# Another order of the attention work between the gate tiles, with units that share a bank visited together

## What was changed

TensorE's order inside a step changes from transposes, value products, scores to value products, scores, transposes. Of the dilated attention, units 6 and 7 are visited together in step 7. Of the stick-breaking attention, pairs begin with unit 4 and not 8: units 4 to 11 alternate between block 2 (384 columns) and block 0 (128 columns), which share a bank of 512 columns, and units 12 to 15 are block 1 in two pairs. Blocks 3, 2 and 1 now put their results in bank 6, block 0 in bank 7, with new waits for bank 6 ahead of units 4 and 12. The parts left out below are the same substitutions in the other functions (column offsets, waits for both units of a visit).

```diff
+        def dil_step(u, lag):
+
+            v = u - lag
+            if v < 6:
+                return [v] if v >= 0 else []
+            return [6, 7] if v == 7 else []
+
+        def dil_visited(u):
+
+            return 8 if u >= 6 else u + 1
+
+        def dil_column(u):
+
+            return 256 if u == 7 else 0
+
...
         def sb_unit(w):
 
-            n, hp = 3 - w // 4, w % 4
+            if 4 <= w < 12:
+                n, hp = 2 - w % 2 * 2, w // 2 - 2
+            else:
+                n, hp = 3 if w < 4 else 1, w % 4
             return n, hp, P * (n + 1)
 
         def pair(buf, nk):
             return buf[:, 0:2 * nk].rearrange("p (a b) -> p a b", a=2)
 
-        SB_DOUBLE = 8
+        SB_DOUBLE, SB_BLOCKS, SB_ENDS = 4, (3, 2, 1, 0), (4, 12, 16, 16)
 
         def sb_step(i, lag):
 
@@ -677,14 +695,18 @@
         def sb_columns(w):
 
             nk = sb_unit(w)[2]
-            at = nk * (w % 2) if w >= SB_DOUBLE else 0
+            at = sb_unit(w - 1)[2] if w >= SB_DOUBLE and w % 2 else 0
             return slice(at, at + nk)
 
         def rest(w, nk, shift=0):
             return Cs[w % 2][:, :, 512 - nk + shift:512 + shift]
 
+        def sb_blocks_done(i):
+
+            return {7: [0], 15: [1], 19: [2, 3]}[i] if i in (7, 15, 19) else []
+
         def ob_bank(n):
-            return 7 - n % 2
+            return 6 if n >= 1 else 7
...
             def ob_hi_copy(k):
-                n = 3 - k
-                act.wait_ge(sb_pv, 4 * k + 4)
+                n = SB_BLOCKS[k]
+                act.wait_ge(sb_pv, SB_ENDS[k])
...
             def ob_lo(k):
-                n = 3 - k
+                n = SB_BLOCKS[k]
                 dve.wait_ge(ob_hi, k + 1)
...
-                if i >= 7 and (i - 7) % 4 == 0:
-                    ob_lo((i - 7) // 4)
+                for k in sb_blocks_done(i):
+                    ob_lo(k)
...
             def dil_scores(u):
                 n, jp, nb, w, c1 = dil_unit(u)
-                if u >= 1:
+                at = dil_column(u)
+                if 1 <= u < 7:
                     pe.wait_ge(logits_done, 3 * u)
-                else:
+                elif u == 0:
                     pe.wait_ge(near_lo, 4)
...
             pe.wait_ge(late_scaled, 2)
             for u in range(DIL_STEPS):
                 full_slab(T_GATE_A + u, Ah, Al, 0, ONE)
-                if 0 <= u - 2 < 8:
-                    dil_turn(u - 2)
                 if u % 2 == 0 and 0 <= u - 4 < 8:
                     dil_pv(u - 4)
                     dil_pv(u - 3)
-                if u < 8:
-                    dil_scores(u)
+                for v in dil_step(u, 0):
+                    dil_scores(v)
+                for v in dil_step(u, 2):
+                    dil_turn(v)
...
                 pe.wait_ge(sb_pt_copied, w + 1)
                 if w == 0:
                     pe.wait_ge(evac_done, T_GATE_B)
-                if hp == 0 and w >= 8:
-                    pe.wait_ge(ob_ready, w // 4 - 1)
+                if w == 4:
+                    pe.wait_ge(ob_ready, 1)
+                elif w == 12:
+                    pe.wait_ge(ob_ready, 2)
...
                     full_slab(T_UP_A + i - 16, Bh, Bl, 0, ONE)
-                for w in sb_step(i, 2):
-                    sb_turn(w)
                 if i % 2 == 0 and 0 <= i - 4 < 16:
                     sb_pv_mm(i - 4)
                     sb_pv_mm(i - 3)
                 for w in sb_step(i, 0):
                     sb_scores_mm(w)
+                for w in sb_step(i, 2):
+                    sb_turn(w)
```

More of the change, by code:

```diff
@@ L1325, in dil_copy @@
                 n, _, _, _, c1 = dil_unit(u)
-                ncol = c1 + (P if n < 2 else 2 * P)
-                act.wait_ge(pt_psum, u + 1)
+                ncol, at = c1 + (P if n < 2 else 2 * P), dil_column(u)
+                act.wait_ge(pt_psum, dil_visited(u))
                 if u >= 2:
                     act.wait_ge(pv_done, u - 1)
-                act.activation(PT[u % 2][:, :, 0:ncol], ps[:, 4:6, 0:ncol], ACT.Copy).then_inc(pt_copied, 1)
+                act.activation(PT[u % 2][:, :, 0:ncol], ps[:, 4:6, at:at + ncol], ACT.Copy).then_inc(pt_copied, 1)
             def dil_scale(u):
@@ L1351, in _ @@
                     convert(T_GATE_A + u + 1)
-                if 0 <= u - 3 < 8:
-                    dil_copy(u - 3)
-                if 0 <= u - 2 < 8:
-                    dil_scale(u - 2)
-                if 0 <= u - 1 < 8:
-                    dil_exp(u - 1)
+                for v in dil_step(u, 3):
+                    dil_copy(v)
+                for v in dil_step(u, 2):
+                    dil_scale(v)
+                for v in dil_step(u, 1):
+                    dil_exp(v)
                 if u >= 5 and u % 2 == 1:
@@ L1406, in _ @@
                     sb_sigmoids(w)
-                if i >= 7 and (i - 7) % 4 == 0:
-                    ob_hi_copy((i - 7) // 4)
+                for k in sb_blocks_done(i):
+                    ob_hi_copy(k)
                 if i % 2 == 0 and 2 <= i <= 16:
@@ L2075, in dil_softmax @@
                 n, jp, nb, w, c1 = dil_unit(u)
-                lg, ncol = Lg[u % 2], c1 + 2 * w
-                dve.wait_ge(scores_done, u + 1)
+                lg, ncol, at = Lg[u % 2], c1 + 2 * w, dil_column(u)
+                dve.wait_ge(scores_done, dil_visited(u))
                 if u >= 2:
@@ L2081, in dil_softmax @@
                     dve.scalar_tensor_tensor(out=lg[:, b, 0:c1], in0=D0[:, 256 - c1:256],
-                                             scalar=8.0 * SLOPES[2 * jp + b], in1=ps[:, 2 + b, 0:c1],
+                                             scalar=8.0 * SLOPES[2 * jp + b], in1=ps[:, 2 + b, at:at + c1],
                                              op0=ALU.mult, op1=ALU.add).then_inc(logits_done, 1)
                 dve.tensor_tensor(lg[:, :, c1:ncol].rearrange("p b (g x) -> p b g x", g=2),
-                                  ps[:, 2:4, c1:ncol].rearrange("p b (g x) -> p b g x", g=2),
+                                  ps[:, 2:4, at + c1:at + ncol].rearrange("p b (g x) -> p b g x", g=2),
                                   D12[:, 2 * jp:2 * jp + 2, :, P - w:P], ALU.add).then_inc(logits_done, 1)
@@ L2113, in _ @@
             for u in range(DIL_STEPS):
-                if 0 <= u - 2 < 8:
-                    dil_norm(u - 2)
+                for v in dil_step(u, 2):
+                    dil_norm(v)
                 if u > 8:
@@ L2119, in _ @@
                     scaled(T_GATE_A + u - 1, GA[:, u - 1, :], ONE)
-                if 0 <= u - 1 < 8:
-                    dil_softmax(u - 1)
+                for v in dil_step(u, 1):
+                    dil_softmax(v)
                 convert(T_GATE_A + u + 1)
@@ L2811, in dil_scores @@
                         rows = slice(DH * b, DH * b + DH)
-                        pe.matmul(ps[:, 2 + b, 0:c1], q[rows, n * P:(n + 1) * P],
+                        pe.matmul(ps[:, 2 + b, at:at + c1], q[rows, n * P:(n + 1) * P],
                                   k[rows, (n + 1 - nb) * P:(n + 1) * P], start=(i == 0), stop=(i == 2))
                 for g in (1, 2):
-                    i, col = 2 * g + jp, c1 + (g - 1) * w
+                    i, col = 2 * g + jp, at + c1 + (g - 1) * w
                     for c in range(4):
@@ L2825, in dil_turn @@
                 n, jp, nb, w, c1 = dil_unit(u)
-                lg = Lg[u % 2]
+                lg, at = Lg[u % 2], dil_column(u)
                 pe.wait_ge(p_norm, 2 * u + 2)
@@ L2833, in dil_turn @@
                     for i in range(nb):
-                        pe.transpose(ps[:, 4 + b, i * P:(i + 1) * P], lg[:, b, i * P:(i + 1) * P], ident[:, :])
+                        pe.transpose(ps[:, 4 + b, at + i * P:at + (i + 1) * P], lg[:, b, i * P:(i + 1) * P], ident[:, :])
                 for b in range(2):
                     if n < 2:
-                        mm = pe.transpose(ps[0:2 * w, 4 + b, c1:c1 + P], lg[:, b, c1:c1 + 2 * w], ident[:, :])
+                        mm = pe.transpose(ps[0:2 * w, 4 + b, at + c1:at + c1 + P], lg[:, b, c1:c1 + 2 * w], ident[:, :])
                         continue
```

## The computation

```python
o_a = dilated_attention(heads_a(q_a), heads_a(k_a), heads_a(v_a))          # 12 heads, softmax with ALiBi
o_b = stick_breaking_attention(heads_b(q_b), heads_b(k_b), heads_b(v_b))   # 8 heads of 64
g_a = jax.nn.sigmoid(gl_a + bg_a)
g_b = jax.nn.sigmoid(gl_b + bg_b)
merged = g_a * (o_a @ w_up_dil[layer]) + g_b * (o_b @ w_up_sb[layer])
x = x + merged @ w_out[layer]
...
# stick breaking, one block of 128 queries:
z = jnp.einsum('bhqd,bhkd->bhqk', q_blk, kt).astype(jnp.float32) * scale
log_one_minus = jnp.where(causal, jax.nn.log_sigmoid(-z), 0.0)
suffix = lax.cumsum(log_one_minus, axis=3, reverse=True) - log_one_minus
a = jnp.where(causal, jnp.exp(jax.nn.log_sigmoid(z) + suffix), 0.0)
return jnp.einsum('bhqk,bhkd->bhqd', a.astype(vt.dtype), vt)
```

## Where the time went without the edit

| | |
|---|---|
| time before, median of 3 runs | 1391.29 us (1390.62 to 1391.34) |
| the profiled execution's own time | 1391.27 us |
| its span in the profile | 1389.5 us |
| TensorE matmul (PE) busy | 1382.3 us, 99% of the span |
| VectorE (DVE) busy | 938.0 us, 68% |
| ScalarE (ACT) busy | 611.5 us, 44% |
| granted TensorE clock, mean | 0.999 of full speed |

### One profiled run, no edit

The page is one execution under the profiler, slowest core; times in us unless marked ns, Lnnn a source line. Parts: engine busy times, 40 slices in busy tenths (PEclk is TensorE's granted clock), DMA queues, the critical chain, the costliest instruction groups (busy, mean ns, idle before and its releaser), DMA issues.

```text
span 1389.5 us, 21605 instructions
## 1 busy us (share of the span) xinstructions
PE 1382.3 (99%) x8606; PEld 1177.6 (85%) x8606; DVE 938.0 (68%) x1292; ACT 611.5 (44%) x870; POOL 212.5 (15%) x218
## 2 busy tenths in 40 slices
PE   9999999999999999999999999999999999999998
PEld 7887888787888989889888997878888998989886
DVE  6636433766667759587686678656757858758785
ACT  5324532654444435353454435344444525344363
POOL 5000000000022302113233020000022211302410
PEclk9999999999999999999999999999999999999999
DMA  5223123212336946637332322332236663827473
GB/s 188 91 92 114 62 64 105 76 38 74 102 106 152 213 105 165 166 95 178 104 102 83 92 70 76 92 106 86 85 99 150 164 164 103 211 91 201 131 171 117
DMA packets 154220, 162.75 MB, mean 117 GB/s; under 512 B 4170, under 2 KB 141844, under 8 KB 154148
## 3 DMA queue, kind: packets, MB, share of 16 engines
q1 hardware_dynamic: 121012, 129.21, 28.9%
q0 software_dynamic: 33120, 32.51, 12.9%
q10 hardware_dynamic: 16, 0.00, 0.0%
HBM read 158.83 MB, written 2.10 MB: 116 GB/s over the span
## 4 chain that ended last, share of the span: by engine, by line
PE 99%; ACT 0%; DVE 0%; issue 0%; POOL 0%; POOLq 0%; ACTq 0%
PE ps L2498 61%; PE ps L2563 18%; PE ps L2494 4%; PE ps L2520 4%; PE ps L2651 3%; PE ps L2625 2%; PE ps L2721 1%; PE ps L2939 1%; PE ps L2911 1%; PE ps L2925 1%; PE ps L3031 1%; PE ps L2698 0%; PE ps L2812 0%; PE ps L3112 0%; PE ps L2855 0%; PE ps L2873 0%
## 5 line engine op out<-in xcount | busy, mean ns | idle before, releaser
L2498 PE MATMUL ps<-AA,wh 128*128 128x512 f32 x1312 | 413.6, 397 | 0.0
L2498 PE MATMUL ps<-BB,wh 128*128 128x512 f32 x1088 | 341.7, 395 | 0.2 <-issue 0.2
L2498 PEld LDWEIGHTS ps<-AA,wh 128*128 128x128 f32 x1312 | 243.6, 188 | 60.1 <-issue 2.9
L2498 PE MATMUL ps<-AA,wl 128*128 128x512 f32 x656 | 258.2, 394 | 0.0
L2498 PEld LDWEIGHTS ps<-BB,wh 128*128 128x128 f32 x1088 | 202.5, 188 | 49.5 <-issue 1.8
L1011 ACT ACTIVATE wh<-raw 128x1024 fp32r<-128x1024 f32 (+2 forms) x139 | 131.0, 942 | 233.7 <-PE ps L2498 175.6
L2498 PE MATMUL ps<-BB,wl 128*128 128x512 f32 x544 | 213.9, 393 | 0.0
L1563 DVE TENSOR_TENSOR wl<-raw,wh 128x1024 fp32r<-128x1024 f32 (+2 forms) x139 | 157.1, 1131 | 59.0 <-ACT wh L1011 58.7
L2498 PEld LDWEIGHTS ps<-AA,wl 128*128 128x128 f32 x656 | 123.4, 188 | 28.3
L2498 PEld LDWEIGHTS ps<-BB,wl 128*128 128x128 f32 x544 | 102.3, 188 | 23.2
L2563 PE MATMUL ps<-Hl,wh 128*128 128x256 f32 x400 | 112.1, 280 | 0.0
(11 more groups left out here) (426 smaller groups left out, 2506.8 us busy)
## 6 DMA issues: line engine op xcount, KB each, us to landing
raw<-in_w_in SPq DMA_DIRECT2D x38, 1024.0 KB, 5.4
raw<-in_w_ff SPq DMA_DIRECT2D x31, 1024.0 KB, 5.4
raw<-in_w_mlp_in SPq DMA_DIRECT2D x16, 1024.0 KB, 5.5
raw<-in_w_mlp_out SPq DMA_DIRECT2D x16, 1024.0 KB, 5.2
zf<-in_w_mlp_out POOLq DMA_DIRECT2D x52, 256.0 KB, 4.8
zf<-in_w_ff POOLq DMA_DIRECT2D x48, 256.0 KB, 4.5
raw<-in_w_out SPq DMA_DIRECT2D x8, 1024.0 KB, 5.2
arena<-in_x SPq DMA_DIRECT2D x4, 512.0 KB, 6.9
```

What stands on the lines that cost most here:

```text
L2498: last = pe.matmul(dense_psum(t_ps, kind), a[:, k, :], b[:, o0 + k, col0:col0 + S1], start=start, stop=stop)
```

## A guess before measuring

TensorE was taken to set the pace; plus 3.5 us of waits and minus 1.0 us of savings gave plus 2.5 at most, taken as 2.2 for overlapping records: 1393.5 us, range 1390.0 to 1395.2 us.

## On the chip

About level: a run takes 0.17% more time than it did.

The changed kernel took 1393.15 us (median of 22 runs, 1392.63 to 1395.19) against 1391.18 us for the kernel before (22 runs): 2.0 us slower by the medians. The ratio of the means is 1.0017, 95% interval 1.0011 to 1.0023. Five of the 22 runs lie at 1394.9 to 1395.2 us, at the same granted clock (0.999 to 1.000) as the others; no profile caught one, and what sets them apart is not known. The profiled execution took 1392.75 us, its span is 1391.0 us.

A forecast was written before the change was run, and what follows sets the result against it.

The forecast's parts named there:

- The two waits: Stick-breaking attention, TensorE stalls for bank 6 ahead of value products: 2.3 us at unit 12, 0.9 us at unit 4.
- A third: Step 3: the copy ahead of the sigmoids may hold the next scores by 0.3 us.
- The savings: Both attention stages: two stick-breaking score visits (0.4 us each) and one dilated switch go, minus 1.0 us.
- The order: Inside a step: reorder alone keeps the number of switches; scores then transposes cost what scores then a gate tile do.
- The dilated pair: Dilated stage, units 6 and 7 visited together: one switch out of the scores goes, 0.2 us.
- The stick-breaking pairs: Stick-breaking stage, pairs from unit 4: two score visits go, 0.4 us each.
- records that overlap: Whole sum: records of one engine overlap by some tenths, so 2.5 us at most is taken as 2.2 us.
- The rival: VectorE, held by these chains, brings evictions and weight conversions late; each stall grows by half, 1395.0 us; slower given 0.29.
- the case in which the waits are met: Both stages: no stalls for the bank, and transposes hide the way out of the scores, 1389.5 us; no chance of its own.

## Afterwards

### Why the prediction was right

**The main cause.** The change made the kernel 2.0 us slower (1393.15 against 1391.18 us) because TensorE now waits twice, 0.95 and 2.13 us, for a PSUM bank (where its results lie) to be read out ahead of the value products of units 4 and 12 of the stick-breaking attention. Three blocks of queries that took two banks in turn now share one, and the read-out stands last in the queues of ScalarE and VectorE, behind the probabilities of the next pair. With nothing but the read-out moved ahead of that work, both waits vanished and the stick-breaking stage (from its first half gate tile to the second up-projection) fell from 89.65 to 86.99 us, where the kernel before has 87.34. That kernel took 1391.05 us, 1.05 us less than the kernel before on the same chip by the medians and 0.6 us by the means. Its ratio to the kernel before (0.9986 to 1.0004) includes no change and does not meet that of the changed kernel (1.0011 to 1.0023).

**It takes both halves of the change.** With the new order alone the kernel was 0.73 us under the one before, with the pairs and the shared bank alone 0.55 us under it (both intervals include no change), and neither showed a wait for the bank over 0.04 us. With the old order the transposes come before the value products and scores, so ScalarE's copies began 1.0 us before the scores of the last pair ended, and the read-out ended 5.2 us after those scores. With the transposes last the copies began 1.1 us after the scores, and the read-out ended after 7.2 us, while TensorE came for the bank at 5.2 to 5.3 us in either case.

**The two waits were forecast from rows of the kernel before**, by adding up what stands ahead of the read-out (transposes, copies, a sigmoid, scans and products, the read-out: 7.4 us) and what TensorE has to do meanwhile (5.1 us for unit 12, 6.5 us for unit 4). Forecast 2.3 and 0.9 us, measured 2.13 and 0.95. A third, of 0.3 us ahead of the scores of step 3, measured 0.2. One term has no row: the transposes were put at 0.97 us, where the rows have 0.87 behind a gate tile and 1.04 behind scores; as it stands in both sums, it drops out of the difference. The Trainium skill, "PSUM — Partial Sum Buffer", section "Engine vs sequencer instructions", says that the queues of ScalarE and VectorE are strictly first in, first out. The trace agrees: ScalarE's part of the read-out ended at 321.71 us, behind its sigmoids, and VectorE began its own at 323.61, directly behind the last product, though the block had been complete since 316.21.

**The savings came out near their sum, but not where they were put.** Forecast: 1.0 us, of which 0.8 by two score visits less in the stick-breaking stage, 0.2 by one switch less in the dilated stage, and nothing by the order. Measured: 1.3 us, since 3.3 us of waits left the two stages 2.0 us longer.
- *The order* was mis-sized. Scores followed by transposes were taken to cost what scores followed by a gate tile do, 0.2 us. They cost 0.15 (1.02 against 0.87 us; in the dilated stage 0.59 against 0.44), and the gate tile behind the transposes is free of it (5.57 against about 5.77 us). The order alone shortened each stage by 0.36 us, in the stick-breaking stage in spite of the 0.2 us wait.
- *The dilated pair* was mis-sized. Taken for 0.2 us, it was worth 0.02 us in the kernel with the pairs alone. The scores of its second unit took the same 0.48 us directly behind the small score matmuls of the first unit as in a visit of their own, and the gate tile behind the step that lost its scores still took 5.76 us, now behind value products. No switch went.
- *The stick-breaking pairs* were sized rightly, but not their whole effect. Taken for 0.8 us, they won 0.82 us up to the last value products of the stage with the pairs alone. Behind them 0.2 us were lost: two blocks are now finished in the same step, VectorE reads both out before it makes the low part of an up-projection tile's weights, and TensorE's weight load waits 0.40 us for that part, where it waited 0.16. The stage as a whole was 0.61 us shorter.

Of the switches the Trainium skill, "TensorEngine Tiling (Array Packing)", section "Key Properties", says that changing the tiling mode, and not only the tile, drains TensorE. The trace fits that, with 0.15 to 0.2 us for each change from the 64-row score matmuls to the 128-row transposes or gate matmuls, and nothing from transposes to gate matmuls; that the engine drains there, no run shows.

**The sum.** In the stick-breaking stage 3.3 us of waits less about 1.0 us of savings make the +2.3 us of the traces (87.34 to 89.65), the dilated stage gives back 0.3, and +2.0 is left. The medians say the same; the means say 2.3 us and the two profiled spans 1.5 us, so the close agreement is in part chance. The forecast was +2.2: a sum of 2.5 (waits 3.5, savings 1.0), lowered by 0.3 us for records that overlap, which no row sizes. It was right for its main reason, the waits. That it came so near is luck in two places: the errors in the savings partly cancelled (the order won 0.72 us where nothing was forecast, the pairs alone 0.63 where 1.0 was), and the 0.3 us taken off happened to cover most of the 0.5 us by which the sum of 2.5 was too high.

**The alternatives.** The rival, that VectorE would also bring its evictions and weight conversions late until each stall grows by half (1395.0 us), came about in the profiled execution only as the 0.2 us of the late weights; the stalls did not grow. In the kernel with the read-out moved ahead one more such wait, of 0.28 us, shows, once the larger wait no longer hides it. Five of the changed kernel's 22 runs took 1394.9 to 1395.2 us; whether the rival is behind them stays open, as none of them was profiled. Of the case in which the waits are met and transposes hide the way out of the scores (1389.5 us), the first half failed and the second held by about 0.05 us a visit.

### What to carry to other kernels

When TensorE is saturated, price a reordering by two sums taken from the rows: what TensorE still has to do before it comes back to a bank, and what stands in the reading engines' queues ahead of that bank's read-out; only their difference is paid. Where a bank is reused within two steps, look at the place of its read-out in an in-order queue: here moving it ahead of the next unit's work was worth 2.7 us of the stage, more than the reorder and the pairing won together (about 1.4 us in the traces), though it made some weights late. Finishing two blocks in one step also puts two read-outs ahead of whatever else that engine owes. And two changes that are each harmless alone can spend the same slack, so test them apart and together.

### What was not expected of the hardware

Transposes behind the 64-row scores pay less for the change of shape (0.15 us) than a gate tile does (0.20 us). A gate tile behind transposes pays nothing, as the rows of the kernel before already showed for half a tile: 24 matmuls in 5.57 us, against 5.60 us for 24 in an unbroken run of 120. The order of the small jobs inside a visit is therefore worth about 0.05 us a visit by itself.
